# A two-layer mLSTM and gMLP trunk on eight cores: two programs chosen by the core's role, and an uneven split of the sequence

## The edit

The program reads a role word and branches to one of two emitted programs. The even core runs without prefix on 2176 tokens, in passes of 9 and 8 units; its state starts as zeros, and `first_rows` norms its first pass. The odd core runs the prefix over 17 units, and then 1920 tokens in passes of 8 and 7. The weight ring has five slots in place of six, and tiles are sized for 9 units. The output projections square each block of 512 columns at its eviction, run their last block in the same two groups as the others, and use four row buffers (stage B) or five (stage E). In stage A the gain of the head norm has one buffer in place of two, `hz` has three, and the state is copied earlier.

```diff
 ALU = mybir.AluOpType
 
 D = 2048
-NTOK = 2048
+SEQ = 4096
 KC = D // 128
 H = 8
 EPS = 1e-6
 IN0 = 16400
 IN1 = 12288
-NWSLOT = 6
-PREFIX = 16
-PASSES = (8, 8)
-NM = max(PASSES)
+NWSLOT = 5
+UNITS = 17
+PASSES_E = (9, 8)
+PASSES_O = (8, 7)
+NTOK = UNITS * 128
+NM = 9
 
 
...
             for k in range(nk):
                 wq.chunks.append((key, [(0, 512, wv[:, k * 8:(k + 1) * 8, c0:c0 + 512])]))
 
-        for half in range(2):
-            for j in range(4):
-                add_cols(("K", j), w_in0v, 2048 + j * 512)
-        for h in range(H):
-            add_cols(("V", h), w_in0v, 4096 + h * 512)
+        if PREFIX:
+            for half in range(2):
+                for j in range(4):
+                    add_cols(("K", j), w_in0v, 2048 + j * 512)
+            for h in range(H):
+                add_cols(("V", h), w_in0v, 4096 + h * 512)
         for _ in PASSES:
             for h in range(H):
...
 
         def consts():
             tk.dma("pool", wgs, wg[:], w_in0v[:, :, 16384:16400], writes=[wgb])
-            wq.prime(NWSLOT - 4)
+            wq.prime(NWSLOT - 4 if PREFIX else NWSLOT - 2)
             for i, (t_, d_, b_) in enumerate((
...
 
         gain_sem = tk.dsem()
 
-        def norm_set(lay, nrows, junk=None):
-            xnb = [lay.get("xnb%d" % i, [2048], BF16) for i in range(2)]
+        def norm_set(lay, nrows, nx=2):
+            xnb = [lay.get("xnb%d" % i, [2048], BF16) for i in range(nx)]
             gbc = lay.get("gbc", [2048], F32)
             rows = [lay.get("row%d" % i, [2048], F32) for i in range(nrows)]
-            junk = junk or lay.get("junk", [2048], BF16)
-            return NormSet(rows, xnb, gbc, junk)
+            return NormSet(rows, xnb, gbc)
 
         smc = [0]
 
...
             tk.dma("sp", ns.sems[k], r, src, reads=list(reads), writes=[rb])
             return (r, rb)
 
-        def norm_sq(ns, row):
+        def norm_sq(ns, row, xi):
+
             r, rb = row
             ss = stat()
-            tk.op("act", lambda a: a.activation(out=ns.junk[0], in_=r, func=AF.Square, scale=D ** -0.5,
+            x, xb = ns.xnb[xi % len(ns.xnb)]
+            tk.op("act", lambda a: a.activation(out=x, in_=r, func=AF.Square, scale=D ** -0.5,
                                                 accum_out=sm[:, ss:ss + 1]),
-                  reads=[rb], writes=[ns.junk[1], smb[ss]])
+                  reads=[rb], writes=[xb, smb[ss]])
             rstd(ss)
             return ss
 
...
             lk = Lay(R4, (xbytes + 31) // 32 * 32)
             kts = [lk.get("kt%d" % i, [4, 384], BF16) for i in range(4)]
             accs = [lk.get("acc%d" % i, [384], F32) for i in range(3)]
-            junk = lk.get("junk", [2048], BF16)
-            ns = norm_set(Lay(R2, 2 * PREFIX * 1024), 2, junk)
+            ns = norm_set(Lay(R2, 2 * PREFIX * 1024), 2, 3)
             for t_, b_, _ in wslots[-2:]:
                 ns.rows.append((t_[:, :, :].rearrange("p a b -> p (a b)").bitcast(F32), b_))
                 ns.sems.append(tk.dsem())
-            xnsem = [tk.dsem() for _ in range(2)]
...
             lm = Lay(R4, ne * 4096)
             mt, mtb = lm.get("MT", [KC, 512], BF16, parts=True)
             cst = [lm.get("cst%d" % i, [512], F32) for i in range(1)]
-            tx = lm.get("tx", [2048], BF16)
+            tx = Lay(R2, PREFIX * 4096).get("tx", [2048], BF16)
             tmp = XTmp(R2, n0)
             l2 = Lay(R2, 2 * PREFIX * 1024)
             trow = l2.get("trow", [2048], F32)
             tgbc = l2.get("tgbc", [2048], F32)
             assert l2.off <= 3 * PREFIX * 1024 and n0 * 4096 <= 2 * PREFIX * 1024
-            tns = NormSet([trow], [tx], tgbc, (tx[0], tx[1]))
+            tns = NormSet([trow], [tx], tgbc)
             m_done = [False]
...
 
                 t1(0)
                 for s in range(n0):
-                    sc.defer(3 * s + 2, lambda s=s: t2(s))
-                    sc.defer(3 * s + 4, lambda s=s: t3(s))
+                    sc.defer(3 * s + 5, lambda s=s: t2(s))
+                    sc.defer(3 * s + 7, lambda s=s: t3(s))
 
             def after_m():
...
                                reads=[tb], writes=[Cdb[h]])
                         cn += 1
                     wq.done(2)
+
+
+        def first_rows(S, n):
+            ns = norm_set(Lay(R2, r2n - 49152), 4)
+            tk.op("dve", lambda v: v.memset(S.xt.ap[:, :, 0:4], 0.0), writes=[S.xt.halo])
+            for h in range(H):
+                tk.op("dve", lambda v, h=h: v.memset(nst[:, h, :], 0.0), writes=[nstb[h]])
+            st = {}
+
+            def n1(i):
+                if i < n:
+                    st[i] = norm_load(ns, xm[i * 128:(i + 1) * 128, :])
+
+            def n23(i):
+                if i < n:
+                    ss = norm_sq(ns, st[i], i)
+                    norm_scale(ns, st[i], ss, i)
+                    n1(i + 4)
+
+            n1(0)
+            ns.set_gain(g0bc_d)
+            for i in range(1, 4):
+                n1(i)
+            consts()
+            n23(0)
+            nxt = [0]
+
+            def ready(k):
+                while nxt[0] < min(k, n):
+                    i = nxt[0]
+                    nxt[0] += 1
+                    n23(i + 1)
+                    norm_T(ns, i, S.xt, i)
+
+            return ready
 
 
...
             S.Cb = [la.get("Cb%d" % i, [2, 512], BF16) for i in range(2)]
             S.kp = [la.get("kp%d" % i, [256], BF16) for i in range(2)]
             S.ST = [la.get("ST%d" % i, [128], BF16) for i in range(2)]
-            S.hg = [la.get("hg%d" % i, [512], F32) for i in range(2)]
+            S.hg = la.get("hg", [512], F32)
             S.sz = [la.get("sz%d" % i, [512], BF16) for i in range(3)]
-            S.hz = [la.get("hz%d" % i, [512], F32) for i in range(2)]
+            S.hz = [la.get("hz%d" % i, [512], F32) for i in range(3)]
             S.ybf = [la.get("ybf%d" % i, [512], BF16) for i in range(3)]
             S.junk = la.get("junk", [512], BF16)
             lb = Lay(R4)
             S.xr = [lb.get("xr%d" % i, [512], F32) for i in range(5)]
             S.ns = norm_set(lb, 3)
+            S.sqj = lb.get("sqj", [512], BF16)
+            S.orow_b = S.ns.rows + [Lay(R4).get("row3", [2048], F32)]
+            S.orow_e = S.orow_b + [Lay(R4, 10240).get("row4", [2048], F32)]
+            S.hsq = sb("hsq", [128, NM, 4], F32)
+            S.hsqb = [Buf("hsq%d" % i) for i in range(n)]
...
         wssem = [tk.dsem() for _ in range(2)]
 
 
-        def phase_a(S, n, p):
+        def phase_a(S, n, p, ready):
             xt = S.xt
             last = p == len(PASSES) - 1
+            fresh = p == 0 and not PREFIX
 
             def load_head(h):
-                if h < H:
-                    tk.dma("sp", hgsem[h % 2], S.hg[h % 2][0], hgbc_d[:, h * 512:(h + 1) * 512], writes=[S.hg[h % 2][1]])
+                if h < H and fresh:
+                    C, Cb_ = S.Cst[h % 2]
+                    tk.op("pool", lambda g: g.memset(C, 0.0), writes=Cb_)
+                if h < H and not fresh:
                     C, Cb_ = S.Cst[h % 2]
                     tk.dma("sp", csem[h % 2], C, Cd[h * 256:(h + 1) * 256, :].rearrange("(c p) e -> p c e", p=128),
                            reads=[Cdb[h]], writes=Cb_)
...
             def y_gain(h, c, sz, szb):
-                hz, hzb = S.hz[c % 2]
-                tk.op("pool", lambda g: g.tensor_tensor(out=hz, in0=S.hg[h % 2][0], in1=sz, op=ALU.mult),
-                      reads=[szb, S.hg[h % 2][1]], writes=[hzb])
+                hz, hzb = S.hz[c % 3]
+                tk.op("pool", lambda g: g.tensor_tensor(out=hz, in0=S.hg[0], in1=sz, op=ALU.mult),
+                      reads=[szb, S.hg[1]], writes=[hzb])
...
+                tk.dma("sp", hgsem[0], S.hg[0], hgbc_d[:, h * 512:(h + 1) * 512], writes=[S.hg[1]])
                 wts = wq.cur(("qk", h), 2)
                 for (u0, um) in pieces_of(n):
                     t0 = u0 * 128
+                    if h == 0:
+                        ready(u0 + um)
                     for b in range(4):
...
+                    if s == 1:
+                        state_out(h, 0)
                 wq.done(2)
-                state_out(h, 0)
...
+                            y_gain(h, s, sz, szb)
+                            sc.defer(2, lambda h=h, s=s: y_chain(h, s))
+                            sc.defer(4, lambda h=h, s=s: y_trans(h, s))
                         if pos % 2 == 0:
                             slot_a(h, pos // 2)
                         else:
                             slot_b(h, pos // 2)
-                        if kind == "z":
-                            y_gain(h, s, sz, szb)
-                            sc.defer(1, lambda h=h, s=s: y_chain(h, s))
-                            sc.defer(4, lambda h=h, s=s: y_trans(h, s))
...
-        def out_phase(S, n, ub, key, res, resb, finish):
+        def out_phase(S, n, ub, key, res, resb, orow, finish):
...
             def load_row(s):
                 if s < n:
                     u = ub + s
```

(181 more changed lines are left out.)

10 lines of the change are left out of this document (4 added, 6 removed).

## What the kernel has to compute

```python
def mlstm_layer(xn, w_in, conv_w, conv_b, gate_b, head_g, w_out):
    p = xn @ w_in                                   # 2048 -> 16400: q | k | v | o | z | i | f
    qk = silu(causal_depthwise_conv(p[..., :4096], conv_w, conv_b))     # 4 taps
    q, k, v, o, z = ...                             # 8 heads, q and k 256 wide, v 512 wide
    ig = i + gate_b_i; lf = log_sigmoid(f + gate_b_f)
    hc = mlstm_cell(q * 256 ** -0.5, k, v, ig, lf)  # state per head: C (256, 512) and n (256)
    hc = rmsnorm_per_head(hc * sigmoid(o)) * head_g
    return (hc * silu(z)) @ w_out                   # 4096 -> 2048

def gmlp_layer(xn, w_in, ln_g, ln_b, w_s, b_s, w_out):
    u, v, z = split(xn @ w_in)                      # 2048 -> 3 * 4096
    v = layernorm(gelu(v)) * ln_g + ln_b
    sv = einsum('gts,bcsgd->bctgd', tril(w_s), chunks_of_128(v)) + b_s
    return (gelu(u) * sv * silu(z)) @ w_out         # 4096 -> 2048

h = x + mlstm_layer(rmsnorm(x), ...)
h = h + gmlp_layer(rmsnorm(h), ...)
return rmsnorm(h)
```

## The kernel as it stood

| | us |
|---|---|
| time before, median of 3 | 5170.49 (5168.48 to 5215.96) |
| the profiled execution, its time | 5172.57 |
| the profiled execution, span of the slowest core (core 1) | 5171.5 |
| spans of the even cores 0, 2, 4, 6 | 5164.2, 5135.0, 5170.8, 5129.9 |
| spans of the odd cores 1, 3, 5, 7 | 5171.5, 5158.5, 5145.8, 5161.7 |
| TensorE busy | 4877.3 (94%) |
| VectorE, ScalarE, GpSimd busy | 1749.7 (34%), 1530.7 (30%), 564.9 (11%) |

### Its profile

The page is one execution under the profiler, slowest core; times in us unless marked ns, Lnnn a source line. Parts: engine busy times, 40 slices in busy tenths (PEclk is TensorE's granted clock), DMA queues, the critical chain, the costliest instruction groups (busy, mean ns, idle before and its releaser), DMA issues.

```text
span 5171.5 us, 72405 instructions; the slowest of 8 cores (5129.9 to 5171.5 us)
## 1 busy us (share of the span) xinstructions
PE 4877.3 (94%) x26856; PEld 2433.9 (47%) x26856; DVE 1749.7 (34%) x3224; ACT 1530.7 (30%) x2871; POOL 564.9 (11%) x679
## 2 busy tenths in 40 slices
PE   3798979999999999999999899999999999999998
PEld 2564444444444444444444444555555444444443
DVE  3671033444444312023343234444444120243422
ACT  3451133333333302432221134333333024322201
POOL 0000001111111100000000011111111100000000
PEclk8899989999999999999999999999999999999999
DMA  8475475555555488645458874444444776554567
GB/s 197 95 110 86 77 136 72 74 74 75 75 75 71 76 146 172 93 68 81 70 78 198 194 125 72 72 72 72 72 72 66 146 171 94 79 76 72 81 136 199
DMA packets 433050, 526.14 MB, mean 102 GB/s; under 512 B 15168, under 2 KB 376000, under 8 KB 425664
## 3 DMA queue, kind: packets, MB, share of 16 engines
q0 software_dynamic: 368144, 335.63, 47.2%
q1 hardware_dynamic: 64560, 185.88, 11.6%
HBM read 794.16 MB, written 62.91 MB: 166 GB/s over the span
## 4 chain that ended last, share of the span: by engine, by line
PE 83%; DMA 8%; DVE 3%; issue 3%; ACT 2%; POOL 1%; SPq 0%; DVEq 0%; ACTq 0%; POOLq 0%
PE ps_PJ L606 27%; PE ps_PJ L1285 17%; PE ps_PJ L588 12%; PE ps_PJ L1150 6%; PE ps_PK L1150 4%; PE ps_PK L606 3%; PE ps_PN L1150 2%; DMA sb_w<-w_out 2%; PE ps_PJ L805 2%; DMA out<-sb_scr 1%; PE ps_PN L606 1%; PE ps_PK L805 1%; PE ps_PN L973 1%; DMA sb_w<-w_in 1%; DMA c_scr<-sb_scr 1%
## 5 line engine op out<-in xcount | busy, mean ns | idle before, releaser
L606 PE MATMUL ps_PJ<-sb_w,sb_xnT 128*128 128x512 bf16 x7184 | 1599.5, 379 | 4.4 <-DMA sb_w<-w_in 4.4
L606 PEld LDWEIGHTS ps_PJ<-sb_w,sb_xnT 128*128 128x128 bf16 x7184 | 695.9, 98 | 813.5 <-issue 10.4
L1285 PE MATMUL ps_PJ<-sb_xnT,sb_w 128*128 128x512 bf16 x4096 | 904.9, 379 | 0.0
L588 PE MATMUL ps_PJ<-sb_xnT,sb_w 128*128 128x388 bf16 (+1 forms) x3840 | 600.6, 316 | 49.1 <-DVE sb_xnT L511 22.9
L1285 PEld LDWEIGHTS ps_PJ<-sb_xnT,sb_w 128*128 128x128 bf16 x4096 | 395.5, 98 | 453.5
L598 DVE SCALAR_TENSOR_TENSOR sb_scr<-ps_PJ,sb_convw,sb_scr 128x384 f32<-128x384 f32 (+1 forms) x864 | 489.3, 572 | 185.3 <-ACT sb_scr L593 120.4
L189 POOL DMA_DIRECT2D sb_w<-w_in x288 | 254.8, 893 | 2295.0 <-PE ps_PJ L606 530.4
L588 PEld LDWEIGHTS ps_PJ<-sb_xnT,sb_w 128*128 128x128 bf16 x3840 | 375.8, 99 | 247.7 <-issue 73.1
L1150 PE MATMUL ps_PJ<-sb_w,sb_YT 128*128 128x512 bf16 x1984 | 441.0, 381 | 9.7 <-DMA sb_w<-w_out 9.7
L1150 PE MATMUL ps_PK<-sb_w,sb_YT 128*128 128x512 bf16 x1408 | 314.5, 382 | 11.3 <-DMA sb_w<-w_out 11.3
L1150 PEld LDWEIGHTS ps_PJ<-sb_w,sb_YT 128*128 128x128 bf16 x1984 | 193.9, 98 | 243.5 <-issue 16.1
(11 more groups left out here) (187 smaller groups left out, 4245.9 us busy)
## 6 DMA issues: line engine op xcount, KB each, us to landing
sb_w<-w_in POOLq DMA_DIRECT2D x224, 1024.0 KB, 15.0
sb_w<-w_out POOLq DMA_DIRECT2D x64, 1024.0 KB, 17.2
sb_w<-w_in POOLq DMA_DIRECT2D x64, 512.0 KB, 12.1
h_scr<-sb_scr SPq DMA_DIRECT2D x112, 256.0 KB, 6.9
sb_scr<-h_scr SPq DMA_DIRECT2D x32, 768.0 KB, 8.5
sb_scr<-xm SPq DMA_DIRECT2D x64, 256.0 KB, 7.2
sb_scr<-h_scr SPq DMA_DIRECT2D x64, 256.0 KB, 6.6
out<-sb_scr SPq DMA_DIRECT2D x16, 1024.0 KB, 8.8
```

The lines of the kernel that those rows point to most:

```text
L588: tk.mm([lambda p, kc=kc: p.matmul(pj[:, 0:n + 4], lhsT=wts[kc // 8][0][:, kc % 8, c0:c0 + 128], rhs=xt.ap[:, kc, t0:t0 + n + 4], start=(k ...
L606: tk.mm([lambda p, kc=kc: p.matmul(pj[:, :], lhsT=xt.cols(kc, s), rhs=wts[kc // 8][0][:, kc % 8, :], start=(kc == 0), stop=(kc == KC - 1)) ...
L1285: tk.mm([lambda p, kc=kc: p.matmul(pj[:, 0:m * 128], lhsT=wts[kc // 8][0][:, kc % 8, c0:c0 + 128], rhs=xt.cols(kc, u0, m), start=(kc == 0) ...
```

## Timing with the edit

Faster: a run takes 4.4% less time than it did.

The changed kernel takes 4953.94 and 4959.57 us; the ratio to the kernel before is 0.9559 (95% interval 0.9475 to 0.9644).

A forecast was written before the change was run, and what follows sets the result against it. TensorE was taken to bound the kernel, with the odd core setting the end: 5171 - 260 + 30 = 4941, then -30, -10, +25 and a few us, about 4927; predicted 4925 us, 4865 to 4995 in 8 cases of 10.

The forecast's parts named there:

- What bounds the kernel: Whole kernel: TensorE bounds it, busy 998 of 1031 us in second-pass stage A; the slower role, the odd core, sets the time.
- the forecast for the even cores: Even core: loses the 753 us prefix, gains one unit (+272), keeps a start of about 90 us: about 4780 us.
- The moved unit: Odd core: one main unit less, about 272 us, taken as -260 for stage heads and tails; one prefix unit more, +30.
- The +30: Odd core's prefix: one extra unit adds about 14 us of M products and 15 us of K columns, rounded up.
- Row buffers, and squares taken at eviction: Odd core's two E stages: five row buffers and the square taken earlier give back about 30 us.
- Stage A: Stage A on the odd core: its buffers and order give -10 us.
- Five slots: Weight ring: only one chunk of the next block is loaded; waits of 1 to 3 us at most of 16 blocks, +25.
- The branch: Branch to one of two programs, on the odd core: costs a few us.
- The strongest way to the other side: Weight ring: each of 16 blocks waits once for a whole 17.2 us landing, 275 us; time about 5200 us.

## Afterwards

### Why the prediction was right, and where it was 32 us low

The time forecast was 4925 us, and the kernel takes 4954 to 4960. The main cause of the gain is the moved unit: with the rest of the change kept and only the split made even again, the kernel takes 5174 to 5201 us, the same as before the change (ratio 1.001, 0.9988 to 1.0033). All other parts of the change nearly cancel each other, -48.8 us for the reworked stages and +61.4 us for the weight slot that was given up. The slot is why the forecast was low: it cost 36 us more than forecast, and the reworked stages gave 9 us more.

- **What bounds the kernel.** The step was that TensorE's work on the odd core sets the end, so one unit less is one unit's time less. It held: the odd cores end last, at 4934 to 4959 us, the even ones at 4802 to 4823; the forecast for the even cores was 4780.
- **The moved unit, forecast as -260 for a main unit and +30 for a longer prefix, -230 in all.** Measured by making the split even again: -228.8 us on the mean of the odd cores. The prefix unit cost 22 us (718.9 to 740.9; 12 to 34 us on the single cores) and the main unit gave 251: 125 in stage A, 54 in B with the first gMLP projection, 56 in the rest of the gMLP, and only 15.5 in E; pass 1, whose work is the same, took 0.9 us more. Both halves were forecast some 8 to 9 us too large. That the sum is right to 1 us is luck, since these errors cancel. The +30 was worded as a sixteenth of TensorE's busy time in the two windows of the prefix, which would be 37 us; its terms 14 and 15 fit the M products (230.0 us) and the K columns (252.8 us) alone.
- **Row buffers, and squares taken at eviction, forecast as -30 us in the two stages E.** With an even split and six slots, which leaves the reworked stages and the two programs as the difference from the kernel before, the stages E took 229.4 and 235.9 us in place of 248.6 and 245.5: -28.8 us. The reason given, a last block that moves in steps of one output store, is only a part of it: TensorE's wait for the last eviction of the first stage E fell from 11.4 to 1.1 us (mean of the odd cores), and its waits for weight chunks in the two stages, which the step did not count, from 8.5 us to none. Taking the added row buffers out of the changed kernel cost 12.5 us in the two stages E, 7.3 us in the head behind the first of them and 8.6 us in the stages B, 28 us together, where the prefix, which they do not touch, also came out 6.4 us longer.
- **Stage A, forecast as -10 us.** In the run with an even split and six slots, heads 1 to 7 of the two passes gave 8.7 and 4.0 us. Not forecast were the prefix, 17 us shorter, and the first head after it, 11 us longer. One unit's norm had moved into that head, and TensorE waits there 15.8 us in place of 6.3 (mean of the odd cores) for ScalarE's copies of the prefix's last results, which wait for the store before them.
- **Five slots, forecast as +25 us. This is the term that was mis-sized.** With the split even, six slots in place of five take 61.4 us off the odd cores. The mechanism was right: TensorE waits for chunks of the output weights once a block (512 columns of an output projection, four chunks), in 16 of 16 blocks on one core and in 10 to 13 on the others, and these waits go from 48.2 us (mean of the odd cores) to 0. The step had counted waits of 1 to 3 us; they took 0.3 to 9.2 us, and 28.5 of the 48.2 us were in the last blocks of the four stages.
- **What hangs on these waits** was not in the sum at all. With five slots the matmuls of the output projections were busy 15.0 us longer (mean) for the same count, and pass 2 began 11.0 us late on its first weight chunk. Right behind one wait sixteen matmuls took 6.49 us, at a granted clock of 0.54, where the next sixteen took 3.62; that this is the whole of the 15.0 us is not shown.
- **The branch, forecast at a few us.** What could be its price shows only at the start, and was not tried alone. On the odd cores of the changed kernel the first weight chunk is asked for at 9.3 to 11.9 us in place of 1.5 to 1.6, and the first matmul runs at 24 to 38 us in place of 16 to 17. By the first matmul of the K columns nothing is left of it: 59 to 62 us, before 57 to 68.

The parts as measured on the mean of the odd cores: 5159.4 before, -48.8 for all the reworked stages, +61.4 for the slot, -228.8 for the unit, 4943.2. They close because each is the difference of two spans. The forecast had -40, +25 and -230. The strongest way to the other side was a whole landing of 17.2 us waited for in each of 16 blocks, 275 us. A wait in most blocks did come, but most of the landing was covered, and the 61.4 us are nearer to the forecast's 25.

What stays open: an uneven split with six slots was not tried, so that the slot costs as much there is only argued, from waits of 54 to 77 us on the odd cores of the changed kernel against 42 to 62 us with the even split. The buffers and the order of stage A, the squares and the regrouped last block were not tried one by one.

### What to carry to other kernels

When one role of core does more than another, price the imbalance first: a unit of work taken from the slower role is worth its busy time in every stage, and each half of that sum, the unit dropped and the unit added, came out within 10 us here. Then ask what memory pays for it: a ring of weight slots must hold all chunks of the block in use and those that are needed before the next release plus one landing; count in chunks what is loaded at the moment of each first use, and price a shortage as the landing time less the work that covers it, for each block. By the median landing, 17.0 us, and the 13.8 us of matmuls that cover it, that gives 3.2 us a block on the core that waited most, where 3.9 were measured, and too little on the others, whose last blocks waited longest: price those for themselves. Add what hangs on the waits: here 48 us of them came with 15 us of slower matmuls and 11 us of late start.

### What the runs showed of the hardware that was not expected

A wait of a few microseconds can leave TensorE at a lower clock behind it. Windows around the 3.83 us wait of the even split with five slots (columns as in the stage windows; PEclk is the third number from the end):

```profile
1790.00:1796.40 6.40, 6.40 (x33) 2.87 (x31) 0.00 (x0) 0.69 (x2) 0.00 (x0) 1.00 1.08 248
1796.40:1800.30 3.90, 0.07 (x2) 0.03 (x1) 0.00 (x0) 0.00 (x0) 0.00 (x0) 0.87 1.24 207
1800.30:1806.60 6.30, 6.30 (x16) 2.21 (x17) 0.00 (x0) 0.00 (x0) 0.00 (x0) 0.54 0.71 117
1806.60:1830.00 23.40, 23.40 (x110) 10.61 (x109) 2.77 (x4) 2.90 (x8) 0.00 (x0) 1.00 0.28 91
```

The granted clock was 1.00 before, and 0.54 in the 6.3 us after the wait, near the lower of the two levels (1.2 GHz of 2.4); sixteen matmuls took 6.49 us, where sixteen took 3.62 us right behind them. So this wait of 3.83 us cost about 6.7 us. Behind a wait of 1.09 us in the next block the granted clock stayed at 1.00. After the 16.6 us wait of the changed kernel it was the same:

```profile
4896.00:4908.70 12.70, 0.00 (x1) 0.03 (x1) 0.00 (x0) 0.00 (x0) 0.00 (x0) 0.50 0.45 166
4908.70:4917.80 9.10, 9.10 (x33) 3.74 (x34) 1.27 (x4) 0.72 (x2) 0.56 (x1) 0.77 0.04 12
4917.80:4930.00 12.20, 12.20 (x59) 5.47 (x57) 8.45 (x9) 1.45 (x4) 1.10 (x2) 1.00 0.60 201
```

The clock had fallen to 0.50 during the wait and came back within the next 9 us. The Trainium skill, "TensorE: Matmul & The Clock Gate", section "HAM oscillation — how this bites in real kernels", describes waits for DMA that return the array to its lower clock, so that each next stretch starts cold; these windows agree, with 0.54 and 0.77 behind the two waits.

One chunk of 1024 KB took 30.31 us to land where the median is 16.8. From 4879 to 4889 us, just behind its issue at 4878, SyncE issued the loads of five rows of 1024 KB. The Trainium skill, "DMA: Bandwidth & Descriptors", section "Issuing engines are not separate DMA queues", says that transfers issued by different engines run on the same DMA engines and interleave; the traces bear that out for a small part of this landing at most. On the other three odd cores the same chunk, with the same five loads behind it, landed in 20.9 to 22.2 us; with three row buffers, and three loads behind it, it landed in 18.9 to 20.2 us. In the kernel before, single chunks of `w_out` took up to 40.3 us. What made this one slow stays open.
